# Moving the final norm's products, V's projections and the first decays in an interleaved transformer-block kernel

**Trace summary.** How to read it: one execution, slowest core, us unless ns; L and a number is a source line. 1 busy time by engine, 2 the same in 40 slices (tenths; PEclk the granted TensorE clock), 3 DMA queues, 4 the chain that set the end, 5 groups by cost and what they waited for, 6 DMA issues and landing times.

```text
span 2609.7 us, 49641 instructions; the slowest of 8 cores (2584.8 to 2609.7 us)
## 1 busy us (share of the span) xinstructions
PE 2292.6 (88%) x16120; PEld 1238.8 (47%) x16120; DVE 1308.7 (50%) x2779; ACT 989.3 (38%) x1677; POOL 279.7 (11%) x560
## 2 busy tenths in 40 slices
PE   3777778778768999999999999999999999999798
PEld 1334444455435544545454545445454544545343
DVE  1136777766566346355535634552555356355522
ACT  1445555544433522532252234225322522531311
POOL 2200000100021101110110011010101101110100
PEclk9888999888888999999999999999999999999999
DMA  8667775684562343635544462535445253634533
GB/s 203 178 141 185 176 182 151 153 206 126 77 132 83 105 148 114 202 102 165 164 127 146 128 194 75 172 119 173 140 154 178 90 165 113 202 95 139 189 107 128
DMA packets 395029, 380.33 MB, mean 146 GB/s; under 512 B 110704, under 2 KB 353648, under 8 KB 394784
## 3 DMA queue, kind: packets, MB, share of 16 engines
q1 hardware_dynamic: 372448, 355.77, 45.1%
q0 software_dynamic: 22336, 21.38, 6.4%
HBM read 364.42 MB, written 52.95 MB: 160 GB/s over the span
## 4 chain that ended last, share of the span: by engine, by line
PE 70%; DVE 9%; DMA 9%; issue 6%; ACT 2%; SPq 2%; POOL 1%; DVEq 0%; ACTq 0%; POOLq 0%
PE ps L624 33%; PE ps L898 10%; PE ps L630 4%; PE ps L869 4%; DMA ring<-w_ada 3%; PE ps L665 2%; PE ps L613 2%; PE ps L590 2%; DMA ring<-win_bf 1%; PE ps L755 1%; PE ps L676 1%; DMA ring<-wgu_bf 1%; SPq L952 1%; PE ps L773 1%; DVE arena L1577 1%
## 5 line engine op out<-in xcount | busy, mean ns | idle before, releaser
L624 PE MATMUL ps<-arena,ring 128*128 128x512 bf16 x2816 | 634.4, 380 | 5.5 <-DMA ring<-wgu_bf 3.9
L624 PE MATMUL ps<-h1T,ring 128*128 128x512 bf16 (+1 forms) x1888 | 427.1, 376 | 3.3 <-DMA ring<-win_bf 2.6
L624 PEld LDWEIGHTS ps<-arena,ring 128*128 128x128 bf16 x2816 | 270.1, 98 | 307.9 <-issue 10.8
L898 PE MATMUL ps<-ring,arena 128*128 128x512 bf16 x1408 | 337.4, 388 | 0.1
L624 PEld LDWEIGHTS ps<-h1T,ring 128*128 128x128 bf16 x1888 | 176.1, 99 | 193.0 <-issue 18.4
L1860 ACT ACTIVATE arena<-ps 128x512 f32<-128x512 f32 x176 | 104.4, 597 | 426.3 <-PE ps L624 426.2
L1630 DVE TENSOR_TENSOR arena<-ps,arena 128x512 bf16<-128x512 f32 x176 | 121.5, 691 | 240.1 <-PE ps L624 224.4
L898 PEld LDWEIGHTS ps<-ring,arena 128*128 128x128 bf16 x1408 | 134.8, 100 | 143.1 <-issue 14.7
L1513 DVE TENSOR_TENSOR arena<-ps,cmb 128x512 bf16<-128x512 f32 x192 | 131.6, 686 | 90.0 <-PE ps L755 88.5
L1074 POOL TENSOR_TENSOR st<-st,prm 128x1 f32<-128x1 f32 (+2 forms) x192 | 163.5, 852 | 28.7 <-POOL st L1202 0.4
L1315 DVE CAST arena<-ps 128x512 bf16<-128x512 f32 (+1 forms) x82 | 55.8, 680 | 158.5 <-PE ps L624 158.5
(11 more groups left out here) (223 smaller groups left out, 3366.5 us busy)
## 6 DMA issues: line engine op xcount, KB each, us to landing
ring<-wgu_bf SPq DMA_DIRECT2D x80, 1024.0 KB, 7.1
ring<-win_bf SPq DMA_DIRECT2D x59, 1024.0 KB, 7.7
ring<-wdn_bf SPq DMA_DIRECT2D x32, 1024.0 KB, 6.6
xin<-x_own SPq DMA_DIRECT2D x48, 512.0 KB, 8.4
ring<-w_ada SPq DMA_DIRECT2D x40, 512.0 KB, 7.6
xin<-x_pre SPq DMA_DIRECT2D x32, 512.0 KB, 7.9
ring<-wout_bf SPq DMA_DIRECT2D x16, 1024.0 KB, 13.4
out<-arena SPq DMA_DIRECT2D x32, 512.0 KB, 3.1
```

The costliest lines, as they stand in the source:

```text
L624: mm = pe.matmul(t[:, 0:n], lhsT=wt[:, kc, j * P:(j + 1) * P], rhs=hT[:, kc, c0:TB], start=(kc == 0), stop=(kc == 7))
L898: mm = pe.matmul(psk(("fd", b, hf, tt))[:], lhsT=actT[:, J, tt * P:(tt + 1) * P], rhs=rtile(("d", b, hf, G))[:, j, :], start=(J == 0), sto ...
```

**Old kernel.**

| | before |
|---|---|
| median time of 2 runs, us | 2612.16 |
| profiled execution, us | 2610.97 |
| its slowest core's span, us (cores 2584.8 to 2609.7) | 2609.7 |
| TensorE matmul busy, us (share) | 2292.6 (88%) |
| VectorE busy, us (share) | 1308.7 (50%) |
| ScalarE busy, us (share) | 989.3 (38%) |
| GpSimd busy, us (share) | 279.7 (11%) |
| TensorE busy from 150 to 600 us, blocks without output | 340.2 of 450 us |
| TensorE busy from 1150 to 2350 us, five blocks with output | 1154.5 of 1200 us |
| TensorE granted clock in these two stretches | 0.86 to 0.92; 0.98 to 1.00 |
| chain that ended last, by engine | PE 70%, DVE 9%, DMA 9%, issue 6%, ACT 2% |

**Task.**

```python
def adaln(x, gain, shift, scale):
    return rms_norm(x, gain) * (1 + scale[:, None, :]) + shift[:, None, :]

h = adaln(x, g_norm_mix, shift_m, scale_m)
gate_b, gate_c, h_conv, q, k, v, z, a, bt = split(h @ w_in)
ya = rms_norm(gate_b * causal_depthwise_conv(gate_c * h_conv, conv_w_mix))    # by groups of 64
q, k, v = split(silu(causal_depthwise_conv(concat(q, k, v), conv_w_qkv)))
o = chunked_gated_delta_rule(l2_normalize(q), l2_normalize(k), v, g_dec(a), sigmoid(bt))
yb = rms_norm(o) * silu(z)
x = x + gate_m * (concat(ya, yb) @ w_out)
h = adaln(x, g_norm_ffn, shift_f, scale_f)
gt, up = split(h @ w_gate_up)
x = x + gate_f * ((silu(gt) * up) @ w_down)
return adaln(x, g_norm_final, shift_o, scale_o)
```

**Modification.** In the FFN of block p = b - 1, `final_x` of tiles 0 to 2 stood behind `ffn_down` of the next tile; that of tile 3 stood in the first stage of the next block. All four now stand in that first stage, woven between the output transposes `o_T` and the next projections; the last block keeps the old places. In blocks without output the projections of V stand between the convolutions of K, where they stood behind K's projections; the decays of the block before are woven with K's projections alone, and more of the chunk steps, casts and other extra work goes to the second part. In blocks with output `rows` and the first `decay` stand ahead of the first `conv_m`, and `conv_m` takes its banks from pool "d".

```diff
@@ -446,7 +446,7 @@
             out += [("ffn_down", b, 0, G, tt) for G in range(3) for tt in range(NT)]
             for tt in range(NT):
                 out += [("ffn_down", b, 1, 0, tt)] + ([("final", b, tt - 1)] if tt else []) + [("ffn_down", b, 1, 1, tt)]
-                out += [("ffn_down", b, 1, 2, tt)] + ([("final_x", b, tt - 1)] if tt else [])
+                out += [("ffn_down", b, 1, 2, tt)] + ([("final_x", b, tt - 1)] if tt and b == NB - 1 else [])
             return out + [("final", b, 3)]
 
         def norm_later(steps):
@@ -481,7 +481,7 @@
                 nxt_n, nxt_T = norm_steps(b + 1, 0) if b + 1 < NB else ([], [])
                 dec1, lanes1 = relay_steps(b - 1) if 1 <= b <= nblk_pre else ([], [])
                 s3 = chunk_steps(b - 2, 3) if 2 <= b <= nblk_pre else []
-                n3 = len(s3) * 9 // 20
+                n3 = len(s3) * (9 if full(b) else 6) // 20
                 if not full(b):
                     prep = prep_steps(b)
                     extra = [s for j in ada_of[b] for s in [("ada", j)] + [("ada_load", j + 1, k) for k in range(4)] + [("gap",)]]
@@ -492,10 +492,12 @@
                     if NADA - 1 in ada_of[b]:
                         extra.append(("mod_pp", 1))
                     rest = proj_rest(b) if b == LP else []
-                    n, nc_ = len(extra) * 9 // 20, len(casts) // 2
-                    A = weave(proj_kv(b) + rest, dec1, s3[:n3], extra[:n], casts[:nc_], nxt_n[:8])
-                    at = prep.index(("conv_v", b, 0))
-                    A += weave(weave(prep[:at], nxt_n[8:]) + weave(prep[at:], nxt_T), lanes1, s3[n3:], extra[n:], casts[nc_:])
+                    n, nc_ = len(extra) * 6 // 20, len(casts) // 3
+                    kv, at = proj_kv(b), prep.index(("conv_v", b, 0))
+                    v0, vab = kv.index(("proj", b, 2, 0)), kv.index(("ab", b))
+                    A = weave(kv[:v0] + [kv[vab]] + prep[:1], dec1, s3[:n3], extra[:n], casts[:nc_], nxt_n[:5])
+                    s1 = weave(kv[v0:vab] + kv[vab + 1:] + rest, prep[1:at], nxt_n[5:])
+                    A += weave(s1 + weave(prep[at:], nxt_T), lanes1, s3[n3:], extra[n:], casts[nc_:])
                     for j in ada_of[b]:
                         A.insert(A.index(("ada", j)) + 3, ("ada_sum", j))
                         A.insert(A.index(("ada", j)) + 6, ("ada_x", j))
@@ -515,16 +517,16 @@
                     continue
                 p = b - 1
                 ld, op = out_steps(p)
-                yield from ld + weave(proj_kv(b) if p > nblk_pre else [], [("o_T", p, c) for c in range(NT)] + late)
+                yield from ld + weave(proj_kv(b) if p > nblk_pre else [], weave(late, [("o_T", p, c) for c in range(NT)]))
                 n2, n2T = norm_steps(p, 1)
                 yield from op[:2] + [n2[0], op[2], n2[1], n2[4], op[3], n2[2], n2[5], n2[3], n2[6]]
                 rest = proj_rest(b)
                 at = prep.index(("scal0", b))
                 yield from weave(rest[:2] + [n2[7]] + rest[2:4] + n2T, prep[:at])
                 yield from weave(rest[4:13], prep[at:])
-                yield from weave(rest[13:], dec)
+                yield from dec[:2] + weave(rest[13:], dec[2:])
                 yield from norm_later(weave(ffn_steps(p), sum(chunk_steps(b, 3), []), [("gap",)] * 2 + nxt_n + [("gap",)] + nxt_T + [("gap",)] * 4))
-                late = [("final_x", p, 3)]
+                late = [("final_x", p, tt) for tt in range(NT)]
             p = NB - 1
             ld, op = out_steps(p)
             yield from ld + [("o_T", p, c) for c in range(NT)] + late + op
@@ -827,7 +829,7 @@
                 project(t, rtile(("c", b)), j, h1T, 0 if full(b) else TB - P).then_inc(*c_mm.tick(b, j))
 
             def conv_m(b, c):
-                t = take("n", ("cm", b, c), cm_act.at(b, c))
+                t = take("d", ("cm", b, c), cm_act.at(b, c))
                 if c == 0:
                     pe.wait_ge(*u_dve.at(b, 3))
                     pe.wait_ge(*uh_pool.at(b, "in"))
```

**Forecast.** TensorE was taken to set the time in both halves. From 2612 us: -19 for `final_x`, +5 for `rows` ahead of `conv_m`, -14 for blocks without output (12) and `conv_m`'s banks (2), giving 2584 us, range 2562 to 2606.

**Outcome.** The kernel now needs 0.53% more time.

The kernel after is slower than the kernel before by 0.53%: the ratio of the times is 1.0053, with a 95% interval of 1.0035 to 1.0071. That is 13.8 us of 2612.16. The medians of all runs are 2627.19 us after (16 runs) and 2612.26 us before (15 runs); they also hold runs in which one die had a clearly lower clock, which the ratio leaves out.

What follows compares the result with a forecast made beforehand.

Steps and rivals of the forecast that it cites:

- `final_x` gives 18 to 21 us in seven blocks: FFN tail, blocks with output: moving `final_x` off VectorE ahead of L1546 removes 2.5 to 3 us of TensorE wait per block.
- Rows ahead of `conv_m` costs up to 5 us, `conv_m`'s banks give 2: Blocks with output: waits for the decays' split and `rows` copy lose up to 1 us per block; `conv_m`'s banks save some 2.
- The blocks without output gain 12 us: Two chains through VectorE and ScalarE cost TensorE 47.8 us in 600 us; a quarter of the waits goes, net 12 us.
- the covering by V's projections: Blocks without output: four projections of 1.7 us a block move where TensorE waits for chains; each can cover one wait.
- The rival that I named for a slower kernel: Decays among K's projections cost 4 us more than V's cover in eight blocks, `final_x` delays casts: 2630 us; no own chance.

**Why the prediction was wrong.**

I forecast 2584 us, faster by 28 us, with a range of 2562 to 2606 us; measured was slower by 0.53% [0.35%, 0.71%]. The main cause of the measured loss is the place of the weight loads on SyncE's queue in the blocks without output: the edits there, alone, cost 12.0 us (ratio 1.0046), and with those loads issued sooner, no computing engine's order touched, the changed kernel went from 1.0053 to 0.9959. In the blocks with output a real gain of 27.6 us was taken back by two side effects of the same edits.

- **"`final_x` gives 18 to 21 us in seven blocks": mechanism right, term too small.** Moved alone, with the order of all other steps kept by empty steps in its old places, it gave 27.6 us (ratio 0.9894). The wait itself shrank as I had said, by 2.5 us a block, but the time from one block to the next fell by 4.9 us. I priced the wait of 3.33 us and not what follows it: in the kernel before, TensorE's granted clock was 0.70 in the 8 us around that wait, and 14 matmuls behind it took 5.75 us instead of 3.19. The Trainium skill, in "TensorE: Matmul & The Clock Gate", section "What's actually happening", has the clock at either 2.4 or 1.2 GHz, by how busy the engine has been; the trace agrees (8 matmuls of 512 columns in 1.89 or 3.62 us). I also left out a price paid once: in the last stage, where the four `final_x` and their stores stand ahead of the residual sums, the way to the last FFN grew from 27.1 to 32.1 us.
- **Missing step: the shifted weave.** `weave` spreads each list evenly, so three steps fewer in the FFN's list moved every other step against it. `norm_T`, the transposes of the next block's norm, came one `ffn_down` closer to the output norm's product on VectorE, which has to free their PSUM bank, and TensorE waited 2.8 instead of 1.5 us there. The same move of `final_x` without empty steps in the old places gave only 15.6 us, so this costs 12 us, give or take 8.
- **"Rows ahead of `conv_m` costs up to 5 us, `conv_m`'s banks give 2": direction right, term far too small.** Both edits together, put on top of the moved `final_x`, cost 0.70%, 18 us. The waits that I had in mind (for the split of the decays and for the copy of `rows`, 1.5 and 0.6 us) take the place of some 1.6 us at `conv_m`; that is 0.5 us a block, within the up to 1 us that I had taken. Two costs that I had not priced came on top. The clock falls behind these waits in some blocks: 0.57 in the 8 us that follow, in the kernel after. And TensorE waited longer for weight loads: on the slowest core 13.9 instead of 1.5 us in 1200 us. Five of the eight cores lost under 1 us a block; the slowest lost 4.6 us. Why the loads come later is open.
- **"The blocks without output gain 12 us": wrong, they lost 12.0 us.** I priced chains of VectorE and ScalarE and left out the waits for the loads of `w_ada`, the modulation's weights, which were the largest of that stretch before (28.7 us on the profiled core). Each load is issued in four quarters. In the changed order less of TensorE's work stands between a load's last quarter and its use, and that quarter stands on SyncE's queue behind `lane_in`, a load that waits for the decays to be stored, together with other transfers. So these waits nearly doubled, from 29.5 to 56.3 us (mean of eight cores), and a load of projection weights added 8.6 us. The chains' waits did fall, by 20 us, but only behind the longer ones: with the loads issued sooner they were back at 42 and 67 us (before: 41 and 65).
- **A gain of the forecast's size shows once the loads are sooner, but not by the way that I argued.** The changed kernel with its loads issued sooner has 0.9959, and the edits of the blocks with output alone have 1.0005; the difference, 0.46% or 12 us, is what the new order of the blocks without output and the sooner loads are worth together. The kernel before with sooner loads was not run, so the two cannot be told apart. Since the waits for the chains are no lower than before, the gain is not the covering by V's projections that I had argued; part of it is the waits for `w_ada`, 23.6 against 29.5 us. The rest is open.

The edits of the blocks without output cost 12.0 us and those of the blocks with output 1.3 us, 13.3 us against 13.8 us measured. The 1.3 us are -27.6 for `final_x`, +12 for the shifted weave and +17 for rows and `conv_m` (without the empty steps, 1.0005 less 0.9940); as each of these is the difference of two neighbouring kernels, they add up by themselves, and their sum confirms nothing. The rival that I named for a slower kernel, decays packed among K's projections making TensorE wait for their exponentials, was not it: no wait for them was among the long ones.

**What to carry to other kernels.**

When work moves on the computing engines, look at each in-order queue that feeds them: a load that was just in time is late once its user comes sooner or one more waiting step stands ahead of it. When a step is taken out of an evenly woven list, leave an empty one in its place, or check every pair of steps that shares a bank. Price a wait of TensorE with the clock behind it, and before trading one wait for another see what work surrounds the new one.

**What was unexpected of the hardware.**

- The same instructions with the same waits can lose the clock on one core and not on another: in one execution, with waits of 1.50 and 0.60 us on both, 8 matmuls took 3.62 us on core 0 and 1.89 us on core 7. In the last six blocks it happened four times on core 0 and twice on core 7. The kernel's time is that of the slowest of eight cores, so it holds the worst case, to which on core 0 longer waits for weight loads added as much: periods of 228.8 to 230.3 us on six cores, 232.0 and 233.9 us on two.
- A long wait need not lower the clock: in the kernel before, one of 3.33 us did and one of 3.41 us at the same place of a later block did not. The Trainium skill, in "TensorE: Matmul & The Clock Gate", section "What's actually happening", says that the same kernel can have a different number of slow matmuls at its start from run to run; here the two waits differ within one execution.
